# Sample blocks' gathers as one stream of heads, both tables in turns, with the second table's sums on TensorE

## What was changed

The gathers of blocks 1 to 4 become one stream of 32 periods, one for each head: in it a slot of the first table of one head and a slot of the second table of the head before take turns. Each head's coefficients are made as soon as its 16 dots are done. TensorE adds all 128 slots of each block (`DVE_ROWS` is empty), and two pairs of PSUM banks take turns as accumulators. The rings have 9, 12, 24 and 24 buffers in blocks 1 to 4. Merge, residual, queries, scores, routing and the end of a block (`finish`) are dealt out to fixed places in the periods on every engine. The cut diff:

```diff
         state_slots = [states[:, m].rearrange("p d n -> p (d n)") for m in range(3)]
-        ring = state_slots + [mod_row[:, :, :].rearrange("p a n -> p (a n)")] + UNIT + [EXTRA, arena[:, 19456:20480]]
+        ring = state_slots + [mod_row[:, :, :].rearrange("p a n -> p (a n)")] + UNIT + [EXTRA, arena[:, 19456:20480], arena[:, 8192:9216],
+                                                                                       arena[:, 5120:6144]]
         for tile in (slab[:, :, :, :].rearrange("p a k n -> p (a k n)"), hT[:, :, :].rearrange("p k t -> p (k t)")):
             ring += [tile[:, at:at + D] for at in range(0, tile.shape[1], D)]
         assert len(ring) == len(gathered)
-        ST0, ST1, ST2, MROW, U0, U1, U2, U3, XTRA, LOW = range(10)
+        ST0, ST1, ST2, MROW, U0, U1, U2, U3, XTRA, LOW, MIXED, GAP = range(12)
+        SHARED = list(range(12, len(ring)))
         RINGS = {("P", 0): [U3, XTRA, U0, U1, ST0], ("P", 1): [U3, XTRA, ST0, ST1, ST2, U2]}
-        for table in (0, 1):
-            RINGS["A", table] = [ST0, ST1, ST2, MROW, U3, XTRA, U2, LOW]
-            RINGS["B", table] = list(range(len(ring)))
+        RINGS[1] = [ST0, ST1, ST2, MROW, U3, XTRA, U2, LOW, MIXED]
+        RINGS[2] = RINGS[1] + [GAP, U0, U1]
+        RINGS[3] = RINGS[4] = SHARED + RINGS[2]
+
+        PERIODS = [(e, r) for e in range(1, NB) for r in range(R_HEADS)]
+        STREAM = []
+        for n in range(len(PERIODS) + 1):
+            for i in range(TOPK):
+                if n < len(PERIODS):
+                    STREAM.append((PERIODS[n][0], 0, PERIODS[n][1] * TOPK + i))
+                if n:
+                    STREAM.append((PERIODS[n - 1][0], 1, PERIODS[n - 1][1] * TOPK + i))
         TURN_DOTS = (0, 0, 8, 12)
         LEAD = (4, 5)
         FIRST_DOTS = LEAD[0] + sum(TURN_DOTS)
         slot_of, held_before, times_in = {}, {}, {}
         in_slot, filled, turn_of = {}, [0] * len(ring), {}
-        for e in range(NB):
-            for table in (0, 1):
-                own = RINGS[group_of(e), table]
...
-                    times_in[e, table, j] = filled[s]
-
-        PE_SLOTS = [j for j in range(SLOTS) if j % 4 != 3]
-        DVE_SLOTS = [j for j in range(SLOTS) if j not in PE_SLOTS]
+        for e, table, j in [(0, table, j) for table in (0, 1) for j in range(SLOTS)] + STREAM:
+            key = ("P", table) if e == 0 else e
+            own = RINGS[key]
+            k = turn_of.get(key, 0)
+            turn_of[key] = k + 1
+            s = own[k % 4 if (e, table) == (0, 0) and j < FIRST_DOTS else k % len(own)]
+            slot_of[e, table, j], held_before[e, table, j] = s, in_slot.get(s)
+            in_slot[s] = (e, table, j)
+            filled[s] += 1
+            times_in[e, table, j] = filled[s]
+
+        DVE_ROWS = {1: [], 2: [], 3: [], 4: []}
+        PE_ROWS = {e: [i for i in range(TOPK) if i not in DVE_ROWS[e]] for e in range(1, NB)}
         DIAGS = 8
         diag = [view(6144 + P * i, P) for i in range(DIAGS)]
+        ACC_BANKS = {1: (4, 5), 2: (6, 7), 3: (4, 5), 4: (6, 7)}
+        SCORE_BANKS = {1: (6, 7), 2: (2, 3), 3: (2, 3)}
...
+                def add_pe_row(e, j):
+
+                    pe.wait_ge(diag_ready, added(e, j))
+                    need_row(pe, l, e, 1, j)
+                    for half in (0, 1):
+                        last = mm(ps[ACC_BANKS[e][half]][:, :], diag[(added(e, j) - 1) % DIAGS], row(e, 1, j)[:, 512 * half:512 * half + 512],
+                                  start=(j == PE_ROWS[e][0]), stop=(j == SLOTS - TOPK + PE_ROWS[e][-1]))
+                    last.then_inc(rows_added, 1)
+
+                def head_of_rows(n):
+
+                    e, r = PERIODS[n - 1]
+                    if r == 0:
+                        if e == 2:
+                            w(ex[1].act, ("sc", 3))
+                        elif e > 2:
+                            w(ex[e - 2].dve, ("ffn", 1))
+                    for i in range(TOPK):
+                        if n in range(1, 7) and i in (0, 5, 10):
+                            merge_step("B", 3 * n + 3 + i // 5)
+                        if (n, i) == (7, 10):
+                            merge["B"].join(pe)
+                            mix_product("B", 0, 0)
...
+                        if i in PE_ROWS[e]:
+                            add_pe_row(e, TOPK * r + i)
...
+                def gelu_head(e, r):
+
+                    act.wait_ge(dot_done, e * SLOTS + TOPK * r + TOPK)
+                    ex[e].act.mark(fn(PK["gel"][:, head_slots(r)], PK["dot"][:, head_slots(r)], ACT.Gelu_apprx_tanh), ("gelu", r))
...
+                def coefficient(e, j):
+
+                    used = added(e, j) - 1 - DIAGS
+                    if used >= 0:
+                        act.wait_ge(rows_added, used + 1)
+                    fn(diag[(added(e, j) - 1) % DIAGS], C["ident"], ACT.Copy, scale=PK["coef"][:, j:j + 1]).then_inc(diag_ready, 1)
...
+                def head_of_coefficients(n):
+
+                    e, r = PERIODS[n - 1]
+                    w(ex[e].dve, ("coef", r))
+                    for i in range(TOPK):
...
+                        if i in PE_ROWS[e]:
+                            coefficient(e, TOPK * r + i)
...
-                    coefficients(e)
+                for n in range(1, len(PERIODS) + 1):
+                    gelu_head(*PERIODS[n - 1])
+                    if n < len(PERIODS) and n % 2 == 0:
+                        softmax_pair(PERIODS[n][0], PERIODS[n][1] // 2)
...
+            def head_coefs(e, r):
+
+                dk, h = ex[e].dve, head_slots(r)
+                w(dk, ("grec", r // 2))
+                w(ex[e].act, ("gelu", r))
+                dk.mark(stt(PK["coef"][:, h], PK["gel"][:, h], PK["gs"][:, r:r + 1], PK["gate"][:, h], ALU.mult, ALU.mult), ("coef", r))
...
-                def dots(e, aside, steps_at, gate_at):
-
-                    for j in range(SLOTS):
-                        if j in gate_at:
-                            gate_step(e, gate_at.index(j))
-                        dot(l, e, j)
-                        if e == 1 and j % 5 == 4 and j < 120:
-                            merge_step("B", j // 5)
-                        for _ in range(steps_at(j)):
+                def head_of_dots(n, aside):
+
+                    e, r = PERIODS[n]
+                    route = iter(())
+                    if n + 2 < len(PERIODS):
+                        route = routing(PERIODS[n + 2][0], PERIODS[n + 2][1], PERIODS[n + 2][1] + 1)
+                    for i in range(TOPK):
+                        dot(l, e, TOPK * r + i)
+                        if r % 2 == 0 and i in (0, 8, 9):
+                            pair_gate(e, r // 2, (0, 8, 9).index(i))
+                        if n and i == 2:
+                            head_coefs(*PERIODS[n - 1])
+                        if n and i % 4 == 3 and DVE_ROWS[PERIODS[n - 1][0]]:
+                            add_dve_row(l, PERIODS[n - 1][0], TOPK * PERIODS[n - 1][1] + DVE_ROWS[PERIODS[n - 1][0]][i // 4])
+                        if n == 0 and i in (3, 5, 8, 10, 13, 15):
+                            merge_step("B", (3, 5, 8, 10, 13, 15).index(i))
+                        if n in range(1, 7) and i in (5, 10, 15):
+                            merge_step("B", 3 * n + 2 + i // 5)
+                        for _ in range(2):
+                            next(route, None)
+                        if n in (7, 8, 9, 10, 17, 25) and i >= (6, 0, 3, 3, 3, 3)[(7, 8, 9, 10, 17, 25).index(n)]:
                             next(aside, None)
-                    for _ in aside:
-                        pass
-                    coefs(e)
-
-                def sums(e):
-
-                    aside = iter(())
-                    if e < NB - 1:
-                        w(ex[e].act, ("sc", 3))
-                        aside = routing(e + 1, 0, R_HEADS)
-                    for j in range(SLOTS):
-                        if j in DVE_SLOTS:
-                            add_row(l, e, j, DVE_SLOTS)
-                        else:
-                            for _ in range(3):
-                                next(aside, None)
-                    for _ in aside:
+                    for _ in route:
                         pass
 
...
-                sums(2)
-                for e in range(3, NB):
-                    ex[e].dve.begin()
-                    dots(e, finish(e - 1), lambda j: 1 if j >= 4 else 0, (0, 30, 32, 34))
-                    sums(e)
+                    resid["B"].join(dve)
+                aside = finished_blocks()
+                for n in range(len(PERIODS)):
+                    head_of_dots(n, finish(PERIODS[n][0] - 1) if n in (17, 25) else aside)
+                head_coefs(*PERIODS[-1])
                 for _ in finish(NB - 1):
                     pass
...
-                for e in range(1, NB):
-                    if e == 3:
-                        peq["B"].join(pool)
-                        w(ex[0].dve, ("xb", "ln"))
-                    for table in (0, 1):
```

(225 more changed lines are left out.)

121 lines of the change are left out of this document (66 added, 55 removed).

## The program it belongs to

```python
def block(xb):                                     # 128 tokens
    qry = (xb @ wq).reshape(PEER_BLOCK, R_HEADS, 2, HALF_KEY)
    s = jnp.einsum('prsk,snk->prsn', qry, subkeys).astype(jnp.float32)
    s1, i1 = lax.top_k(s[:, :, 0], PEER_TOPK)
    s2, i2 = lax.top_k(s[:, :, 1], PEER_TOPK)
    ...
    top_s, top_pos = lax.top_k(cand_s, PEER_TOPK)
    idx = jnp.take_along_axis(cand_i, top_pos, axis=-1)
    gate = jax.nn.softmax(top_s, axis=-1).astype(xb.dtype)
    u = jnp.take(u_tab, idx, axis=0)
    act = jax.nn.gelu(jnp.einsum('prkd,pd->prk', u, xb))
    v = jnp.take(v_tab, idx, axis=0)
    return jnp.einsum('prk,prkd->pd', gate * act, v)
```

## The kernel as it stood

| what | value |
|---|---|
| time, median of three runs | 6371.46 us |
| this profiled execution, span | 6373.3 us |
| PE, PEld busy | 4533.3 us (71%), 2907.6 us (46%) |
| DVE busy | 4297.5 us (67%) |
| ACT busy | 1383.5 us (22%) |
| POOL busy | 3223.9 us (51%) |
| software queue (the gathers) | 368640 packets, 1342.34 MB, 55.5% of the span |
| hardware queue | 190942 packets, 385.09 MB, 16.7% |

### Its profile

The page is one execution under the profiler, slowest core; times in us unless marked ns, Lnnn a source line. Parts: engine busy times, 40 slices in busy tenths (PEclk is TensorE's granted clock), DMA queues, the critical chain, the costliest instruction groups (busy, mean ns, idle before and its releaser), DMA issues.

```text
span 6373.3 us, 56154 instructions
## 1 busy us (share of the span) xinstructions
PE 4533.3 (71%) x18943; PEld 2907.6 (46%) x18943; DVE 4297.5 (67%) x8613; ACT 1383.5 (22%) x2712; POOL 3223.9 (51%) x2860
## 2 busy tenths in 40 slices
PE   5888898988676629073577889989777594644628
PEld 3665865447453324031247748645656442221203
DVE  3236767667797686887533377678778768878672
ACT  4324321420101112010144253215200021111101
POOL 0010134326577777777720101343476776777775
PEclk8989999999888869586789999999888797777859
DMA  4353055539899999999962520554598999999998
GB/s 161 136 212 126 26 166 206 184 121 395 303 356 376 356 348 387 357 388 392 413 255 104 203 92 28 176 205 148 222 362 324 355 393 329 379 383 404 367 399 326
DMA packets 559867, 1731.03 MB, mean 272 GB/s; under 512 B 49114, under 2 KB 61552, under 8 KB 559400
## 3 DMA queue, kind: packets, MB, share of 16 engines
q0 software_dynamic: 368640, 1342.34, 55.5%
q1 hardware_dynamic: 190942, 385.09, 16.7%
HBM read 1713.52 MB, written 16.35 MB: 271 GB/s over the span
## 4 chain that ended last, share of the span: by engine, by line
PE 43%; POOL 18%; DVE 16%; DMA 9%; issue 8%; ACT 4%; SPq 0%; DVEq 0%; ACTq 0%; POOLq 0%
PE ps L1350 17%; POOL arena L2534 7%; PE ps L910 5%; POOL states L2534 5%; POOL slab L2534 3%; DVE arena L1988 3%; PE ps L885 3%; PE ps L919 2%; DMA arena<-in_peer_v,peer_idxs 2%; PE ps L1052 2%; PE ps L1269 2%; DMA states<-in_peer_v,peer_idxs 2%; DMA arena<-in_peer_u,peer_idxs 2%; PE ps L1064 1%; POOL hT L2534 1%
## 5 line engine op out<-in xcount | busy, mean ns | idle before, releaser
L2534 POOL DMA_INDIRECT arena<-in_peer_u,peer_idxs x614 | 743.3, 1211 | 521.9 <-DVE arena L1988 335.2
L1988 DVE CUSTOM_DVE_ANT_0 arena<-arena 128x1024 f32<-128x1024 f32 x614 | 748.2, 1226 | 115.0 <-DMA arena<-in_peer_u,peer_idxs 110.1
L2534 POOL DMA_INDIRECT arena<-in_peer_v,peer_idxs x522 | 569.7, 1091 | 324.6 <-DVE arena L2008 135.0
L1350 PE MATMUL ps<-states,arena 128*128 128x512 f32 x1008 | 459.8, 605 | 222.1 <-ACT arena L1718 211.2
L910 PE MATMUL ps<-hT,slab 128*128 128x512 f32 (+1 forms) x2048 | 590.8, 450 | 23.4 <-DVE arena L2282 11.6
L1350 PE MATMUL ps<-arena 128*128 128x512 f32 x1176 | 523.8, 594 | 7.3 <-DMA arena<-in_peer_v,peer_idxs 6.3
L2534 POOL DMA_INDIRECT states<-in_peer_v,peer_idxs x390 | 446.0, 1144 | 158.3 <-issue 85.2
L1718 ACT ACTIVATE arena<-consts,arena 128x128 f32<-128x128 f32 x768 | 302.4, 401 | 977.2 <-PE ps L1350 973.8
L1350 PE MATMUL ps<-slab,arena 128*128 128x512 f32 x552 | 247.5, 603 | 357.8 <-ACT arena L1718 355.8
L1269 PE MATMUL ps<-hT,slab 128*128 128x256 f32 (+1 forms) x2304 | 463.2, 356 | 21.3 <-DMA slab<-in_w_in 18.3
L2534 POOL DMA_INDIRECT states<-in_peer_u,peer_idxs x306 | 382.0, 1248 | 161.8 <-issue 76.9
(11 more groups left out here) (312 smaller groups left out, 9079.9 us busy)
## 6 DMA issues: line engine op xcount, KB each, us to landing
slab<-in_w_in SPq DMA_DIRECT2D x88, 2048.0 KB, 10.0
slab<-in_ada_w SPq DMA_DIRECT2D x23, 2048.0 KB, 8.0
arena<-in_w_branch SPq DMA_DIRECT2D x36, 1024.0 KB, 19.7
slab<-in_w_out SPq DMA_DIRECT2D x12, 2048.0 KB, 17.1
slab<-in_peer_wq SPq DMA_DIRECT2D x12, 2048.0 KB, 18.8
arena<-mod_scratch SPq DMA_DIRECT2D x30, 512.0 KB, 10.6
arena<-in_peer_u,peer_idxs POOLq DMA_INDIRECT x614, 6.3
arena<-in_peer_v,peer_idxs POOLq DMA_INDIRECT x522, 6.3
```

Source lines behind the costliest of these rows:

```text
L1350: last = mm(ps[4 + half][:, :], diag[i % DIAGS], row(e, 1, j)[:, 512 * half:512 * half + 512], start=(i == 0), stop=(j == PE_SLOTS[-1]))
L1988: v.tensor_tensor_reduce(out=row(e, 0, j), in0=row(e, 0, j), in1=h_block(e), scale=1.0, scalar=0.0, op0=ALU.mult, op1=ALU.add, accum_out=p ...
L2534: g_.indirect_dma_start(out=row(e, table, j), out_offset=None, in_=(u_rows, v_rows)[table], in_offset=bass.IndirectOffsetOnAxis(ap=PKU["id ...
```

## Expected

It took the gathers, DMA engines with GpSimd, to bound the sample blocks. Higher rates gain 68 us a layer, less some 8 us for the ends: 60 a layer, 120 in both, so 6250 us, range 6110 to 6400.

## Timing with the edit

The edit cost 2.9% of the run time.

The changed kernel took 6550.44 us (median of four runs, 6543.95 to 6557.54) against 6371.96 us of the kernel before: the ratio is 1.0287, with a 95% interval from 1.0238 to 1.0336. It became slower by 178 us.

A forecast was written before the change was run, and what follows sets the result against it.

The forecast's parts named there:

- The gathers bound the stretch: First layer's four sample blocks, 1733 to 3260 us: DMA engines with GpSimd bind, DMA share 0.98 at 374 GB/s.
- A steady stream drains the ring less at the turns: At turns from one table to the other, steadier gathers raise the rate; 60 us a layer gained after the ends.
- The rates: Blocks one and two reach 380 GB/s, 827 to 792 us; three and four 405 GB/s, 700 to 667 us.
- the ends: First and last head of a layer's stream run with one table alone, costing some 8 us of the gain.
- The other side: Fixed-order engines hold up short rings, 6 us at each of blocks one and two's 16 heads: 6560 us; slower, chance 0.16.
- TensorE's added rows fit: Sample blocks: two 594 ns multiplications for each of 512 rows, about 608 us of 1527, fit on TensorE.

## Afterwards

### Why the prediction was wrong

The main cause of the 178 us is a collision in the ring of row buffers. The gathers of the sample blocks became one stream, in which rows of both tables take turns. At each turn from one sample block to the next, pairs of gathers that follow one another, a first-table row of the new block and a second-table row of the old one, were given the same buffer, because each block counts its gathers from zero over a ring that it shares with the block before. GpSimd, which issues in order, then waited for the first row's landing and dot before it issued the second, about 8 us for each pair where two free gathers take 2.6 us (41 us for 32). There are 24 such pairs in a layer, 16 of them at the last turn. With one counter for blocks 3 and 4, which parts the 16 pairs of the last turn alone, the kernel took 6365.7 us, and with each gather given the buffer of its ring that was filled longest ago, which parts all 24, 6285.35 us, against 6550.44 us as changed: the collisions cost some 265 us in both layers together, and without them the change makes the kernel faster than before by 1.3% (95% interval 1.0 to 1.7%).

Point by point:

- **The gathers bound the stretch: right for blocks 3 and 4.** The sample blocks were said to be bound by the DMA engines and GpSimd, at a DMA share of 0.98. Freed of the collisions, blocks 3 and 4 run at 404 and 410 GB/s with a share of 1.02, and the last block before had 413. In blocks 1 and 2, at 372 and 376 GB/s, the share is near 1 as well (0.97 and 0.99), but GpSimd also waited 83 us, the 0.3 us ahead of any gather counted in, for buffers that a sum of TensorE still held. Giving a quarter of block 1's sums back to VectorE moved the time by no more than the runs vary (6300.77 against 6285.35 us, with overlapping intervals), so taking these additions off VectorE bought nothing there that can be seen; the other blocks' were not tried.
- **A steady stream drains the ring less at the turns: this step failed.** It was said of the turns from one table to the other, and a turn from one block to the next was never looked at, so it stood in the sum at nothing: the stream has three of them in a layer, and there the walk over the buffers is not steady. In place of the 60 us to be gained in a layer, the first layer's stream grew from 1513 to 1603 us. The three periods (32 gathers each) took 80, 64 and 131 us, and with the pairs parted 51, 44 and 41. The diff showed it before any run: 256 gathers of a block, the last 16 of them beside the first 16 of the next, and 240 is a multiple of both 12 and 24, the lengths of the rings of blocks 2 to 4.
- **The rates: close for the stream without collisions, the gain too large.** The sum was 792 us for blocks 1 and 2 (380 GB/s) and 667 us for 3 and 4 (405 GB/s), and 8 us for the ends: 1467 us. With the collisions parted, the stream of the first layer took 400 + 377 + 334 + 349 = 1460 us, at 372, 376, 404 and 410 GB/s, and that of the second 1475 us; before, from the first gather to the last, they had taken 1513 and 1505 us. So 83 of the 92 us that this kernel gained over the one before lie in the streams, where 120 had been forecast. One reason is the base: the 1467 us were set against a window of 1527 us, which runs 14 us past the last gather, and the second layer was taken to be alike. Block 1 gained nothing: 400 us for 240 gathers, so 53 us for 32, as before (422 us for 256).
- **The other side: its number, not its mechanism.** "The engines, in one fixed order, hold up the short rings at every head of blocks 1 and 2" was priced at 6560 us, and 6550 us came. But the heads inside block 2 were not slow (310 us for 7, or 44 us each, against 43 to 44 us for 32 gathers in the second half of block 2 before), and block 1's took 55 us on average (414 us for 240 gathers) against 53 before, so 2 us more and not 6. 185 of the 265 us lay in block 4's first head, in the longest ring. That a total agrees is no sign that its reason does.
- **TensorE's added rows fit: right, from a wrong term.** 594 ns was taken for a product of 512 columns, two for each row, so 608 us a layer. The trace has four records for each row, not two (384 records for 96 rows in the last block before), and the 512 rows of a layer kept TensorE busy for some 997 us in the kernel with all pairs parted (630.4, 254.1 and 112.4 us by buffer). It still fits into 1460 us.

The Trainium skill bears on this last term: "FP8 and Floating Point Precision", section "TensorE Precision Notes", counts four passes through the array for true FP32. For two products of 512 columns, if a pass takes one column per clock, that is an estimated 1.7 us a row at 2.4 GHz; the trace agrees, with 167.12 us for the 96 rows of the last block before, 1.74 us each, at a granted clock of 0.99 (1.00 is 2.4 GHz).

The Trainium skill's "Trainium Kernel Development and Optimization", Best Practices, asks for double buffering so that transfers overlap with compute. The trace agrees: where a ring of 24 named the same buffer twice in a row, that overlap was lost, and the DMA share fell from 1.01 to 0.42.

### What to carry to other kernels

When two sequences share a ring of buffers, write out for each fill how many fills ago its buffer was last taken, above all where one sequence ends and the next begins: a distance of 1 turns the ring into a single buffer, however long it is. One counter for both, or the buffer filled longest ago, keeps the distance at the ring's length. And when a total comes out near a rival's number, still look where in the trace the time lies.

### What the runs showed of the hardware that was not expected

- A single row gather followed by its dot is a slow loop: in the lockstep 5.4 us passed from the start of the gather's issue (2899.50 us) to the start of the dot (2904.89 us), and 8.1 us from one such gather to the next. The Trainium skill, "DMA: Bandwidth & Descriptors", "Anatomy of one DMA", puts a DMA on this path at a fixed 2 us and its bytes at 436 GB/s; for 512 KB that would be an estimated 3.2 us, and for the two gathers that are under way together 4.4 us, somewhat less than the trace has.
- With one core at work the gathers of 4 KB rows ran at 401 to 410 GB/s over stretches of 293 to 349 us. The Trainium skill, "DMA: Bandwidth & Descriptors", section "Bandwidth", gives each core about 358 GB/s when both cores of an HBM domain stream, and up to 425 GB/s for large transfers of a core whose neighbour is idle; the trace agrees with the second.
- TensorE's granted clock fell with the stall: 0.90 in the seven periods before the last turn, 0.66 in it, 0.89 behind it; that is a mixture of its two levels, 1.2 and 2.4 GHz. A row that was summed by itself took 1.95 us for its four records ahead of the turn, at a granted clock of 1.00 (2870 to 2888 us), and 3.75 us in it, at 0.50 (2917 to 2924 us). TensorE waited 5.28 us for this row's data, so the slower sum held up nothing that the trace shows:

```profile
2919.03 3.75 PE L1375 MATMUL ps<-slab,arena 128*128 128x512 f32 x4 [5.28 <-DMA slab<-in_peer_v,peer_idxs]
```
